# Four convolution taps of the second token group moved from TensorE to VectorE, with LayerNorm, output stage and start reordered

**Profiler page.** The page is one execution under the profiler, slowest core; times in us unless marked ns, Lnnn a source line. Parts: engine busy times, 40 slices in busy tenths (PEclk is TensorE's granted clock), DMA queues, the critical chain, the costliest instruction groups (busy, mean ns, idle before and its releaser), DMA issues.

```text
span 1213.4 us, 18673 instructions; the slowest of 8 cores (1211.2 to 1213.4 us)
## 1 busy us (share of the span) xinstructions
PE 1167.9 (96%) x6364; PEld 607.9 (50%) x6364; DVE 643.8 (53%) x787; ACT 400.3 (33%) x685; POOL 98.7 (8%) x178
## 2 busy tenths in 40 slices
PE   4999999999999999999998999999997999999997
PEld 2444444454466666445663444444443566666443
DVE  3233322221398899867296788888566422222232
ACT  5368412234413211252744412211346511111111
POOL 2000000010111110001000111111000100000000
PEclk9899999999999999999999999999999999999999
DMA  8999843379666664325955999766348974444331
GB/s 211 191 212 204 184 71 87 107 148 190 112 104 105 105 107 71 103 93 119 200 98 168 214 151 138 113 115 119 122 106 228 238 145 70 70 70 70 88 91 47
DMA packets 44649, 157.30 MB, mean 130 GB/s; under 512 B 5760, under 2 KB 6912, under 8 KB 44528
## 3 DMA queue, kind: packets, MB, share of 16 engines
q0 software_dynamic: 25136, 90.68, 46.8%
q1 hardware_dynamic: 13200, 43.71, 11.9%
q10 hardware_dynamic: 6224, 21.71, 4.5%
HBM read 211.60 MB, written 36.37 MB: 204 GB/s over the span
## 4 chain that ended last, share of the span: by engine, by line
PE 89%; ACT 4%; issue 3%; DVE 2%; DMA 2%; ACTq 1%; DVEq 0%; SPq 0%; POOLq 0%
PE psg L480 29%; PE psu L485 29%; PE psd L518 26%; ACT sb_xn L711 2%; PE psd L539 2%; DVE sb_stg L923 1%; PE psd L562 1%; PE pst L574 1%; DMA sb_w<-wgu 1%; DMA sb_stg<-xp 1%; ACTq L444 0%; ACT sb_xa L719 0%; ACT sb_sd L713 0%; PE psd L582 0%; ACT sb_xb L766 0%
## 5 line engine op out<-in xcount | busy, mean ns | idle before, releaser
L518 PE MATMUL psd<-sb_w,sb_h 128*128 128x512 bf16 (+1 forms) x1496 | 326.1, 379 | 0.0
L899 DVE TENSOR_TENSOR sb_h<-psu,sb_sg 128x368 bf16<-128x368 f32 (+1 forms) x220 | 131.8, 599 | 266.6 <-PE psu L485 255.3
L676 ACT ACTIVATE sb_sg<-psg 128x368 f32<-128x368 f32 (+1 forms) x220 | 115.6, 526 | 416.7 <-PE psg L480 416.6
L518 PEld LDWEIGHTS psd<-sb_w,sb_h 128*128 128x128 bf16 (+1 forms) x1496 | 147.6, 99 | 171.7
L480 PE MATMUL psg<-sb_xb,sb_w 128*128 128x368 bf16 x1200 | 211.5, 319 | 0.8 <-ACT sb_sg L676 0.5
L485 PE MATMUL psu<-sb_xb,sb_w 128*128 128x368 bf16 x1200 | 211.5, 319 | 0.0
L480 PE MATMUL psg<-sb_xa,sb_w 128*128 128x512 bf16 x800 | 192.3, 384 | 5.8 <-ACT sb_xa L719 3.0
L485 PE MATMUL psu<-sb_xa,sb_w 128*128 128x512 bf16 x800 | 190.6, 381 | 0.0
L711 ACT ACTIVATE sb_xn<-sb_stg 128x1024 bf16<-128x1024 f32 (+1 forms) x68 | 71.7, 1054 | 278.2 <-DVE sb_stg L923 271.3
L480 PEld LDWEIGHTS psg<-sb_xb,sb_w 128*128 128x128 bf16 x1200 | 117.0, 98 | 70.9 <-issue 1.3
L485 PEld LDWEIGHTS psu<-sb_xb,sb_w 128*128 128x128 bf16 x1200 | 117.4, 98 | 69.6
(11 more groups left out here) (99 smaller groups left out, 558.6 us busy)
## 6 DMA issues: line engine op xcount, KB each, us to landing
sb_w<-wgu POOLq DMA_DIRECT2D x88, 512.0 KB, 14.8
sb_w<-wd POOLq DMA_DIRECT2D x44, 512.0 KB, 6.0
xr<-sb_stg ACTq DMA_DIRECT2D x32, 512.0 KB, 3.6
sb_stg<-xr SPq DMA_DIRECT2D x32, 512.0 KB, 4.8
sb_stg<-xp SPq DMA_DIRECT2D x30, 512.0 KB, 10.4
xr<-bout POOLq DMA_DIRECT2D x16, 512.0 KB, 9.4
sb_w<-win POOLq DMA_DIRECT2D x12, 512.0 KB, 16.8
yp<-sb_stg SPq DMA_DIRECT2D x8, 512.0 KB, 2.6
```

Source lines behind the costliest of these rows:

```text
L518: ins = e.matmul(psd[DNO[x] % 2][0:rows, :], lhsT=h[:, j, c0:c0 + rows], rhs=flat_w(n0, flat), start=(j == 0), stop=(j == JC - 1))
L676: e.activation(out=dst[:, 0:N], in_=psg[UNIT_NO[u] % 2][:, 0:N], func=AF.Silu).then_inc(a_g.s, 1)
L899: e.tensor_tensor(out=h[:, j, c0:c0 + N], in0=psu[UNIT_NO[u] % 2][:, 0:N], in1=sg_t[k][:, 0:N], op=ALU.mult).then_inc(v_un.s, 1)
```

**Old kernel.**

| | before |
|---|---|
| median of 3 runs | 1215.75 us (1215.07 to 1271.07) |
| profiled execution, its own time | 1214.91 us |
| span of the slowest core in it | 1213.4 us (cores 1211.2 to 1213.4) |
| PE busy | 1167.9 us, 96% |
| VectorE busy | 643.8 us, 53% |
| ScalarE busy | 400.3 us, 33% |
| convolution tap on VectorE, group 1 (L950) | x92, mean 1294 ns |
| residual addition (L923) | x102, mean 688 ns |
| normalisation (L913) | x51, mean 1284 ns |
| chain of waits that ended last | PE 89%, ACT 4%, issue 3%, DVE 2%, DMA 2% |

**Reference program.**

```python
def layer(x, conv_prev, pool_prev, pos0):              # D_MODEL 1024, D_FF 2816, CONV_WIDTH 31, C_CONV 512
    x = x + 0.5 * swiglu(rmsnorm(x, g1), w1g, w1u, w1d)
    h = rmsnorm(x, gm)
    z = h @ w_in + b_in
    u = z[..., :C_CONV] * sigmoid(z[..., C_CONV:2 * C_CONV])
    p_in = z[..., 2 * C_CONV:]
    u_ext = concatenate([conv_prev, u], axis=1)
    c = depthwise_causal_conv(u_ext, w_dw, b_dw)       # 31 taps, per channel
    c = silu(layernorm(c, ln_g, ln_b))                 # over the 512 channels
    p_ext = concatenate([pool_prev, p_in], axis=1)
    q = multiscale_pool(p_ext, pos0, w_pool, pool_scale)   # windows 2, 4, 8, 16
    x = x + concatenate([c, q], axis=-1) @ w_out + b_out
    x = x + 0.5 * swiglu(rmsnorm(x, g2), w2g, w2u, w2d)
    return x, u_ext[:, -30:], p_ext[:, -15:]
# prompts: 8 x (16 meta + 2048) tokens, zero state; samples: 128 x 4 tokens with state;
# one layer, then a final rmsnorm; the last 30 u and 15 p_in of each sequence are outputs too
```

**Modification.**

`CV` goes from (1, 2) to (1, 1): in group 1, TensorE does 4 taps instead of 8 (48 diagonal matmuls instead of 96, one weight slot less), and VectorE does 27 taps of each of the 4 channel chunks instead of 23 (108 instead of 92). Ten taps instead of 6 come ahead of group 0's output stage, 72 stay beside gate/up, and 26 instead of 14 lie in the down phase. LayerNorm of group 1 moves behind by a block on TensorE and by two half-blocks on VectorE, and its last tile reaches into group 1's output stage. In both output stages VectorE does both residual halves of a block before it normalises the previous block, and the final scaling of block 7 of group 0 moves into group 1's output stage. The taps lie in the constants with the 31 of a channel chunk side by side instead of 4 elements apart. At the start, block 4's load waits for block 2's, the second weight load waits for block 4 instead of block 5, and ScalarE takes blocks 4 to 7 in another order.

```diff
--- before.py
+++ after.py
@@ -49,9 +49,9 @@
 NSG = 4
 HMAX = 1104
 
-CV = (1, 2)
-
-LN_AT = (4, 3)
+CV = (1, 1)
+
+LN_AT = (4, 4)
 
 
 class Signal:
@@ -780,20 +780,20 @@
 
             def ln_second(i):
 
-                if i == 2:
+                if i == 3:
                     ln_copies(1, 0)
-                elif i == 3:
+                elif i == 4:
                     ln_mean(1, 0)
                     ln_copies(1, 1)
                     ln_std(1, 0)
-                elif i == 4:
+                elif i == 5:
                     ln_mean(1, 1)
                     ln_copies(1, 2)
-                elif i == 5:
                     ln_std(1, 1)
+                elif i == 6:
                     ln_out(1, 0)
+                elif i == 7:
                     ln_mean(1, 2)
-                elif i == 6:
                     ln_std(1, 2)
                     ln_out(1, 1)
 
@@ -823,10 +823,11 @@
             for b in range(4):
                 evacuate(("n1", b))
             deviation(("n1", 4))
-            for b in range(5, 8):
-                deviation(("n1", b))
-                if b < 7:
-                    evacuate(("n1", b - 1))
+            deviation(("n1", 5))
+            deviation(("n1", 6))
+            evacuate(("n1", 4))
+            deviation(("n1", 7))
+            evacuate(("n1", 5))
             e.wait_ge(d_const.s, d_const.total())
             for j, t in gu_order(0, 0):
                 silu(0, 0, j, t)
@@ -878,7 +879,7 @@
                 deviation(("out", b))
                 if i >= 2:
                     evacuate(("out", b - 2))
-                if i == 1:
+                if i == 2:
                     ln_out(1, 2)
             for j, t in gu_order(1, 1):
                 silu(1, 1, j, t)
@@ -947,7 +948,7 @@
                         e.wait_ge(a_cv.s, a_cv.at(("c", G, c, len(TILES[G]) - 1)))
                     else:
                         e.wait_ge(v_cv.s, v_cv.at((G, c, k - 1)))
-                    ins = e.scalar_tensor_tensor(out=acc, in0=ubuf[:, c, k:k + Np], scalar=cc(C_WDW + k * 4 + c), in1=acc, op0=ALU.mult, op1=ALU.add)
+                    ins = e.scalar_tensor_tensor(out=acc, in0=ubuf[:, c, k:k + Np], scalar=cc(C_WDW + c * CONV_W + k), in1=acc, op0=ALU.mult, op1=ALU.add)
                     ins.then_inc(v_cv.s, 1)
 
             def history():
@@ -961,7 +962,7 @@
                     e.wait_ge(v_sc.s, v_sc.at((c - 1, 1)))
                 u = usext[:, c, :, :]
                 windows = bass.AP(tensor=u.tensor, offset=u.offset, ap=[u.ap[0], u.ap[1], [1, DSEQ], [1, CONV_W]])
-                taps = consts[:, C_WDW:C_WDW + 4 * CONV_W].rearrange("p (k c) -> p c k", c=4)[:, c, :]
+                taps = consts[:, C_WDW + c * CONV_W:C_WDW + (c + 1) * CONV_W]
                 e.tensor_tensor(out=sprod, in0=windows, in1=taps.unsqueeze(1).unsqueeze(1).broadcast_to([128, NSS, DSEQ, CONV_W]), op=ALU.mult).then_inc(v_sc.s, 1)
                 e.wait_ge(v_sc.s, v_sc.at((c, 0)))
                 e.tensor_reduce(out=seqs(sacc[:, c, :]), in_=sprod, op=ALU.add, axis=mybir.AxisListType.X).then_inc(v_sc.s, 1)
@@ -1064,26 +1065,23 @@
 
             def beside_second(n):
 
-                if n < 6:
-                    conv(3 - n % 2 if n < 5 else len(pending["conv"]))
-                elif n == 8:
+                if n < 8:
+                    conv(4 - n % 2 if n < 7 else len(pending["conv"]))
+                elif n == 10:
                     ln_var(1, 0)
-                elif n == 9:
+                elif n == 11:
                     ln_inverse(1, 0)
-                elif n == 10:
+                elif n == 12:
                     ln_scale(1, 0)
-                elif n == 11:
+                elif n == 13:
                     ln_var(1, 1)
                     ln_shift(1, 0)
-                elif n == 12:
+                elif n == 14:
                     ln_inverse(1, 1)
-                elif n == 13:
                     ln_scale(1, 1)
-                elif n == 14:
+                elif n == 15:
                     ln_var(1, 2)
                     ln_shift(1, 1)
-                elif n == 15:
-                    ln_inverse(1, 2)
 
             def down_phase(f, G):
                 for n, (b, i) in enumerate(halves(G)):
@@ -1096,19 +1094,22 @@
                         beside_second(n)
                     if i == 1 and f == 0:
                         normalise(v)
-                    if i == 1 and f == 1:
+                    if i == 1 and f == 1 and (G, b) != (0, BLOCKS[0][-1]):
                         finish(v)
 
             def out_phase(G):
                 for i, b in enumerate(BLOCKS[G]):
                     v = ("out", b)
                     residual(v, 0, ("o", b, 0), 1.0)
+                    residual(v, 1, ("o", b, 1), 1.0)
                     if i:
                         normalise(("out", b - 1))
-                    residual(v, 1, ("o", b, 1), 1.0)
+                    elif G == 1:
+                        finish(("d2", b - 1))
                     if G == 1 and i == 0:
+                        ln_inverse(1, 2)
+                    elif G == 1 and i == 1:
                         ln_scale(1, 2)
-                    elif G == 1 and i == 1:
                         ln_shift(1, 2)
                 normalise(v)
 
@@ -1162,7 +1163,7 @@
             for c in range(4):
                 sample_bias(c)
             pending["conv"] = [x for x in conv_order if x[0] == 1]
-            conv(6)
+            conv(10)
             e.wait_ge(d_gb1.s, d_gb1.at("g2"))
             out_phase(0)
             for i, (j, t) in enumerate(gu_order(1, 0)):
@@ -1211,7 +1212,7 @@
 
             e.wait_ge(*x_landed(("n1", 1)))
             cast_load()
-            e.wait_ge(*x_landed(("n1", 5)))
+            e.wait_ge(*x_landed(("n1", 4)))
             cast_load()
             e.wait_ge(*x_landed(("n1", 7)))
             cast_load(NW - 2)
@@ -1268,6 +1269,9 @@
             last = list(BLOCKS[1])
             for n in range(2, len(VISITS)):
                 v = VISITS[n]
+                if v == ("n1", 4):
+
+                    e.wait_ge(*x_landed(("n1", 2)))
                 if n >= NSTG and VISITS[n - NSTG] == ("d2", last[0]):
                     store_last(last.pop(0))
                 if v == ("n1", 8):
@@ -1315,8 +1319,8 @@
     put(C_LNB, inp["ln_conv_b"][0])
     put(C_PSC, inp["pool_scale"][0])
     wdw = np.asarray(inp["w_dw"][0], np.float32)
-    for k in range(CONV_W):
-        put(C_WDW + k * 4, wdw[k])
+    for i in range(4):
+        c[:, C_WDW + i * CONV_W:C_WDW + (i + 1) * CONV_W] = wdw[:, i * 128:(i + 1) * 128].T
     return c
```

**Predicted.** TensorE bounds the kernel, but where the taps move VectorE decides when the path goes on. Terms: 0 + 3 - 2.3 + 4 + 1 = 5.7 us faster, 1210 us, range 1204.5 to 1216.

**After the run.** Change in run time: -0.51%.

| | before | after |
|---|---|---|
| median | 1215.91 us | 1209.77 us (5 runs, 1209.64 to 1210.4) |
| ratio | | 0.9949, 95% interval 0.9934 to 0.9965 |
| span of the slowest core, profiled | 1213.4 us | 1208.1 us (cores 1204.5 to 1208.1) |
| PE busy | 1167.9 us | 1163.8 us |
| VectorE busy | 643.8 us | 656.5 us |

The change makes the kernel 6.1 us faster. The forecast was 1210 us, in a range of 1204.5 to 1216.

The account below looks back on a forecast made before the run.

Parts of the forecast that it names:

- The 7.1 us of matmuls that leave TensorE give nothing: Group 1's convolution: half of 96 matmuls go, but the third output half-block waits for VectorE, 4.9 us later.
- The layout of the taps pays for it: Group 1's convolution on VectorE: each sample product falls from 3.79 to 2.25 us; four of them save 6 us.
- After a long idle matmuls run at half speed: 1.4 us back: Third output half-block of group 0: TensorE idles some 8 us, then slow matmuls cost 1.4 us, leaving net 0.
- Group 0's output stage: 3 us gained: Residuals no longer wait behind the normalisation, so stalls of 0.25 us in most blocks, larger at the head, go.
- The down phase loses 2.3 us: Down phase of group 0: TensorE waits for VectorE from about the sixth half-block, 2 us; LayerNorm's copies, 0.3 us.
- LayerNorm's later copies: Down phase of group 0: the copies come a little late for TensorE, 0.3 us lost.
- Group 1's output stage: 4 us gained: About 2 us of the 4.78 us first stall remains, small stalls go, LayerNorm adds some 4 us; net 4 gained.
- LayerNorm's leftovers: Group 1's output stage: LayerNorm work reaching into it brings some 4 us of new waits.
- The start gains 1 us: Start of the kernel: the earlier second weight load gains 1 us.
- The strongest rival that the forecast named: Sample product: tap spacing isn't what slows it; first residual 6 us later, 1217 us; no chance of its own given.

**Why the prediction was right, and which of its terms were not.**

The main cause: the kernel became 6.1 us faster through three small parts of the change, and in spite of the part that gave it its name. With the four taps put back on TensorE, LayerNorm as early as before and the rest of the change kept, the kernel took 1198.0 us, 11.5 us less than the changed one (1209.8). Undone one at a time from the changed kernel, the order of the residual halves in the output stages was worth 8.4 us, the layout of the taps in memory 5.9 us and the reordered start 3.4 us. Moving the taps and LayerNorm alone, in the kernel before, made it 11 us slower.

**"The 7.1 us of matmuls that leave TensorE give nothing."** Held. TensorE's wait for VectorE's first residual grew from 2.35 to 5.79 us. That residual stands behind the sample convolution and now ten taps (12.2 us), and it frees the PSUM bank that the third output half-block needs. With the 96 matmuls back, that wait was gone. The forecast had TensorE idle for some 8 us; it was 5.8, since the convolution itself shrank by less than 7.1 us, from 14.2 to 9.4 us, as TensorE now waited for ScalarE to evict the shorter groups (0.18 us each time); this had no effect on the time at which the third half-block began, 1.4 us earlier than before (forecast 1.2).

**"The layout of the taps pays for it."** Held, nearly to the number: the sample product fell from 3.79 to 2.23 us (forecast 2.25), and the old layout alone in the changed kernel cost 5.9 us (forecast 6). The strided operand was f32 with a step of 16 bytes. The Trainium skill says on the page "SBUF — State Buffer", in the section on the DMA port swizzle, that SBUF has 16-byte cachelines, and that full bandwidth needs at least two accesses to the same line. By that rule, a step of 16 bytes has one access per line, and the trace agrees in that such a step is slower: 1.91 ns an element with the step (3.79 us for 1984) and 1.12 without (2.23 us). The same note lets fp32 data stride by up to 4 elements for free; here a step of 4 was not free, and the measurement decides. No other step was run, so the lines as the reason are not shown.

**"After a long idle matmuls run at half speed: 1.4 us back."** The mechanism held; the size depends on the core. After a wait of 5.8 us the next matmuls in groups of four took 1.86, 1.91, 1.91 and 1.37 us on the slowest core instead of 1.03 (2.8 us lost by their start times), and on another core 1.86 and 1.50 (about 1.3 us). The granted clock fell from 2.4 to 1.2 GHz there (1.00 of full speed before the wait, 0.50 from 636 to 641 us). The page "TensorE: Matmul & The Clock Gate" of the Trainium skill names these two levels in its section "What's actually happening" and puts the lower one down to an idle or cold engine; the trace agrees.

**"Group 0's output stage: 3 us gained."** Held: from the convolution's first matmul to gate/up it fell from 50.4 to 47.2 us, and with the old order of the residual halves alone it was 49.8.

**"The down phase loses 2.3 us."** Held: 80.5 to 82.3 us. With up to four taps for each residual, VectorE falls behind TensorE, and the two PSUM banks hide it for seven half-blocks; the eighth, ninth and tenth wait 0.21, 0.90 and 0.43 us. The 0.3 us of the 2.3 that the forecast gave to LayerNorm's later copies were not there: with LayerNorm late but the taps back on TensorE the phase took 80.3 us.

**"Group 1's output stage: 4 us gained."** This is the term that was mis-sized: 45.6 to 44.0 us, a gain of 1.6. The forecast had about 2 us left of the first wait; it was 3.88 us, and the slow clock came back behind it and behind a second wait of 2.40 us. VectorE stood 3.37 us in front of LayerNorm's variance of the last tile, for a square that ScalarE reached only behind the last block's deviation and a 1.28 us table load. Putting the taps back on TensorE but leaving LayerNorm late kept that standstill at 3.38 us and the kernel at 1204.9 us; with LayerNorm early as well it was 1198.0 us. So of the 11.5 us that the move costs, 7.7 are LayerNorm's lateness. In the forecast's own terms: the first wait, the scaling and the order were to give some 8 us (4 net and 4 of new waits), and with taps and LayerNorm put back the stage did fall by 7.5 us, from 45.6 to 38.1; what was too small is the 4 us for LayerNorm's leftovers, which cost 6.6 us by LayerNorm alone (38.1 to 44.7). Whether 108 taps can be had with an earlier LayerNorm was not tried, nor which of its steps would have to go earlier.

**"The start gains 1 us."** Too low: 1.5 us between the two traces, 3.4 us when only the start was undone, of which 2.3 lie ahead of group 1's convolution. The forecast put it down to the earlier second weight load; the three edits of the start were undone together, so which of them gave it stays open.

**Not forecast at all:** 1.4 us at the head of the last gate/up phase, 166.7 to 165.3 us. They come from the residual order, since with the old order alone they were lost again.

The sum came out within 0.4 us by luck, as errors cancelled: 2.4 us too much in group 1's output stage, against 1.4 us unforeseen in the last gate/up, 0.5 us too little at the start and 0.5 us too much loss in the down phase. The direction was no luck: the order and the layout, the two larger gains, were forecast with their causes. The strongest rival that the forecast named, a slow sample product that the layout would not cure, at 1217 us, is what the kernel with the old layout shows from the other side: 1215.7 us.

**What to carry to other kernels.**

Work taken from the busiest engine is worth only what the next wait allows: look who frees the buffer that it needs next, and what stands in that engine's queue ahead of the freeing step. Put the instruction that releases a bank ahead of work that nobody waits for, above all where that work itself waits for a third engine; this order was worth 8.4 us here (with LayerNorm late), and moving the work without it and the layout cost 11 us. When a change bundles several parts, undo each by itself before keeping all of it: here the part that gave the change its name was the one to drop.

**What the runs showed of the hardware that was not expected.**

The length of a wait did not settle by itself whether TensorE's clock fell. Behind waits of 1.60 us (taps back on TensorE), 2.41 us (kernel before) and 2.98 us (old residual order) the next four matmuls took 1.02 us. Behind one wait of 2.51 us in the changed kernel they took 1.02 us on core 0 and 1.86 us on core 2:

```profile
922.89 1.02 PE L562 MATMUL psd<-sb_xa,sb_xb 128*128 128x512 bf16 x4 [2.51 <-DVE sb_stg L924]
923.21 1.86 PE L562 MATMUL psd<-sb_xa,sb_xb 128*128 128x512 bf16 x4 [2.51 <-DVE sb_stg L924]
```

The wait of 3.88 us at the head of that stage was followed by 1.86 us on the slowest core, but with the old start core 7 had all its next matmuls at full speed:

```profile
913.35 1.02 PE L562 MATMUL psd<-sb_xa,sb_xb 128*128 128x512 bf16 x4 [3.87 <-DVE sb_stg L923]
```

So a wait can cost more than its length, by an amount that differs between cores of one run: in group 1's output stage of the changed kernel PE was busy for 37.78 us of 44.70, and with the taps back on TensorE for 34.94 us of 38.20, with the same matmuls in the stage, 2.84 us less. From the windows of the stage in the two kernels (start:end, length, PE busy, PEld, VectorE, ScalarE, GpSimd, granted clock, DMA share, GB/s):

```profile
904.40:949.10 44.70, 37.78 (x200) 18.08 (x201) 31.88 (x42) 30.31 (x48) 4.23 (x8) 0.92 0.78 227
```

```profile
899.40:937.60 38.20, 34.94 (x202) 17.34 (x201) 29.83 (x40) 27.77 (x45) 4.23 (x8) 1.00 0.90 245
```

The granted clock of the stage is 0.92 in the first and 1.00 in the second.
